# A two-block transformer kernel: three score rows in shared banks, finer semaphore counts, constants made on the chip, column spreads as transposes

### What does this kernel compute?

```python
def first_block_in_short(x):
    h = rms_norm(x, attn_norm_w)
    z = h @ w_in                                # pool input, queries, keys, values, gates
    o = g0 * o_compressed + g1 * o_selected + g2 * o_window     # each a masked softmax over scores
    y_attn = o @ w_attn_br
    y_pool = (pooled @ pool_w * pool_scale) @ w_pool_br
    merged = sigmoid(gate0) * y_pool + sigmoid(gate1) * y_attn
    x = x + merged @ w_o
    u = causal_conv3(rms_norm(x, ffn_norm_w) @ w_up)
    gate, val = split(u)
    return x + (silu(gate) * val) @ w_down
```

### What does the change do?

- The score rows of 128 and 256 columns share bank 0, with one mask matmul of 256 columns for both, and their exponentials wait for the second maximum; the rows of 384 and 512 columns lie in banks 1 and 2. The three groups of transposes now have a bank each (4, 3, 5), and each waits for the low part of its own group of the unit before.
- The merge makes the four small pooling products after the fifth of eight steps of its first sum, into four banks, and splits them ahead of the gates; the second weight split of VectorE moves behind the sums of its step.
- The down projection's first item no longer waits for the whole hidden layer, but part by part (8, 16, 22 tiles).
- The epsilons of the norm are set by VectorE and not loaded; a first square root of ScalarE on them stands ahead of the first squares, and ScalarE's wait for the other constants moves behind the four roots.
- Columns are spread over partitions with transposes in place of products with the identity.

```diff
     ach = Chain("act_own")
 
 
-    CON_K = 16 * 3
+    CON_K = 16 * 2
     CON2, CON3, CON4 = CON_K + 16, CON_K + 16 * 2, CON_K + 16 * 5
     got_con = sem("got_con")
 
...
     def spread(pe, out, col):
 
         for t in range(TT):
-            mm = pe.matmul(out[:, P * t:P * t + P], col(t), ident[:, :], start=True, stop=True)
+            mm = pe.transpose(out[:, P * t:P * t + P], col(t), ident[:, :])
         return mm
 
     H = (hh, hl)
...
             pe.wait_ge(n_inv, self.c["inv"] + 2 * h + 2)
             out = bank[(self.a, self.b)[h] + 1]
             for t in range(2 * h, 2 * h + 2):
-                mm = pe.matmul(out[:, P * t:P * t + P], rrn[:, t:t + 1].to_broadcast([P, P]), ident[:, :],
-                               start=True, stop=True)
+                mm = pe.transpose(out[:, P * t:P * t + P], rrn[:, t:t + 1].to_broadcast([P, P]), ident[:, :])
             mm.then_inc(n_spread, 1)
 
         def left(self):
...
         @block.scalar
         def _(act):
             act.dma_start(ident[:, :], con[:, CCOL["ident"]:CCOL["ident"] + 128]).then_inc(got_con, 16)
-            act.dma_start(eps[:, :], con[:, CCOL["eps1"]:CCOL["eps1"] + 2]).then_inc(got_con, 16)
             act.dma_start(parm[:, :], par).then_inc(got_con, 16)
             act.sem_inc(g_sig, AHEAD)
+            act.wait_ge(x_root, 1)
+            ach(act, act.activation(rtx[:, 0:1], eps[:, 0:1], ACT.Sqrt))
             for t in range(TT):
                 act.wait_ge(got_x[t], 16)
                 ach(act, act.activation(sqx[:, :], xr[:, t, :], ACT.Square, accum_out=ssx[:, t:t + 1]))
-                if t == 0:
-                    act.wait_ge(got_con, CON_K)
                 act.activation(rtx[:, t:t + 1], ssx[:, t:t + 1], ACT.Sqrt, bias=eps[:, 0:1],
                                scale=1.0 / D).then_inc(x_root, 1)
+            act.wait_ge(got_con, CON_K)
             act.activation(identr[:, :], ident[:, :], ACT.Copy)
             act.wait_ge(w_first, 16)
             act.activation(whi[:, 0, 0:4, :], wraw[:, 0, 0:4, :], ACT.Copy).then_inc(w_first, 1)
...
         def _(dve):
             for early in (g_pool, g_full, g_low, f_act, f_low, e_prod, e_low):
                 dve.sem_inc(early, AHEAD)
+            dve.memset(eps[:, 0:1], EPS1)
+            dve.memset(eps[:, 1:2], EPS2).then_inc(x_root, 1)
             for t in range(TT):
-                dve.wait_ge(x_root, t + 1)
+                dve.wait_ge(x_root, t + 2)
                 dch(dve, dve.reciprocal(rrx[:, t:t + 1], rtx[:, t:t + 1]))
                 dve.tensor_scalar(xn[:, t, :], xr[:, t, :], rrx[:, t:t + 1], None, ALU.mult).then_inc(x_norm, 1)
             dve.wait_ge(w_first, 17)
...
     o_half, o_out, o_high, o_low = sem("o_half"), sem("o_out"), sem("o_high"), sem("o_low")
     UNITS = 4 * (NH // 2)
     POFF = [0, 128, 384, 768]
+    S_BANK, S_OFF, T_BANK = (0, 0, 1, 2), (0, P, 0, 0), (4, 3, 5)
+
+    def score_rows(i):
+        return bank[S_BANK[i]][:, S_OFF[i]:S_OFF[i] + P * (i + 1)]
 
 
 
...
                 pe.wait_ge(q_lo, p + 1)
             for i in range(TT):
                 wd = P * (i + 1)
-                if u:
+                if u and i:
                     pe.wait_ge(p_exp, 4 * (u - 1) + i + 1)
+                elif u:
+                    pe.wait_ge(p_exp, 4 * (u - 1) + 2)
                 for part in (kdh, kdl):
-                    pe.matmul(bank[i][:, 0:wd], qs[:, p % 2, e, P * i:P * i + P], part[:, b, p // 4, 0:wd],
-                              start=(part is kdh), stop=False)
-                pe.matmul(bank[i][:, P * i:wd], identr[:, :], caus[:, :], start=False, stop=True).then_inc(s_done, 1)
+                    pe.matmul(score_rows(i), qs[:, p % 2, e, P * i:P * i + P], part[:, b, p // 4, 0:wd],
+                              start=(part is kdh and i != 1), stop=False, skip_group_check=True)
+                if i == 1:
+                    pe.matmul(bank[0][:, :].rearrange("p (a n) -> p a n", a=2)[:, :, 0:P], identr[:, :],
+                              caus[:, :].unsqueeze(1).to_broadcast([P, 2, P]),
+                              start=False, stop=True, skip_group_check=True).then_inc(s_done, 2)
+                elif i > 1:
+                    pe.matmul(score_rows(i)[:, P * i:wd], identr[:, :], caus[:, :], start=False, stop=True,
+                              skip_group_check=True).then_inc(s_done, 1)
 
         GROUPS = (((0, 0), (2, P)), ((1, 0),), ((3, 0),))
 
         def turn(pe, u, n):
 
             pe.wait_ge(p_scaled, 4 * u + (2 * n + 3 if n < 1 else n + 2))
-            if u or n == 2:
-                pe.wait_ge(t_low, 3 * u - 2 if n == 0 else 3 * u if n == 1 else 3 * u + 2)
+            if u:
+                pe.wait_ge(t_low, 3 * u - 2 + n)
             if n == 0 and u - 1 in TURN_AT:
                 pe.wait_ge(c_turn, 2 * TURN_AT[u - 1] + 2)
-            if u == 0 and n == 1:
+            if u == 0 and n == 2:
                 pe.wait_ge(c_cell, 8)
             for i, c0 in GROUPS[n]:
                 for j in range(i + 1):
-                    mm = pe.transpose(bank[4 + (n > 0)][:, c0 + P * j:c0 + P * j + P],
+                    mm = pe.transpose(bank[T_BANK[n]][:, c0 + P * j:c0 + P * j + P],
                                       pr[:, u % 2, POFF[i] + P * j:POFF[i] + P * j + P], ident[:, :])
             mm.then_inc(t_done, 1)
 
...
 
         def turned(n):
 
-            return [(bank[4 + (n > 0)][:, c0:c0 + P * (i + 1)].rearrange("p (j q) -> p j q", j=i + 1),
+            return [(bank[T_BANK[n]][:, c0:c0 + P * (i + 1)].rearrange("p (j q) -> p j q", j=i + 1),
                      (slice(None), slice(0, i + 1), slice(P * i, P * i + P))) for i, c0 in GROUPS[n]]
 
         @block.scalar
         def _(act):
             def expo(u, i):
                 wd = P * (i + 1)
-                act.wait_ge(s_max, 4 * u + i + 1)
-                act.activation(pr[:, u % 2, POFF[i]:POFF[i] + wd], bank[i][:, 0:wd], ACT.Exp,
+                act.wait_ge(s_max, 4 * u + max(i, 1) + 1)
+                act.activation(pr[:, u % 2, POFF[i]:POFF[i] + wd], score_rows(i), ACT.Exp,
                                bias=nm[:, u % 2, i:i + 1], accum_out=sm[:, u % 2, i:i + 1]).then_inc(p_exp, 1)
 
             def queries_high(p):
...
                     dve.wait_ge(p_exp, 4 * (u - 1))
                 for i in range(TT):
                     dve.wait_ge(s_done, 4 * u + i + 1)
-                    dve.tensor_reduce(nm[:, u % 2, i:i + 1], bank[i][:, 0:P * (i + 1)], AX, ALU.max,
+                    dve.tensor_reduce(nm[:, u % 2, i:i + 1], score_rows(i), AX, ALU.max,
                                       negate=True).then_inc(s_max, 1)
 
             def scaled(u):
...
     def block1_merge():
 
 
-        n0 = new_items(2 * MI)
+        n0, m0 = new_items(2 * MI), new_tiles(0)
 
         @block.sync
         def _(sp):
...
                 a, b = n0 + 2 * i, n0 + 2 * i + 1
                 if i == 0:
                     pe.wait_ge(p_exp, 4 * UNITS)
-                elif i == 1:
-                    pe.wait_ge(t_low, 3 * UNITS)
-                    pe.wait_ge(o_out, NH)
-                else:
+                elif i > 1:
                     pe.wait_ge(g_pool, AHEAD + 2 * (i - 1))
                 item_ready(pe, a)
                 if i == 0:
                     for k in range(KT):
                         pe.wait_ge(o_low, k + 1)
+                        if k == 5:
+                            pe.wait_ge(p_landed, 48)
+                            pe.wait_ge(t_low, 3 * UNITS)
+                            for g in range(4):
+                                if g == 2:
+                                    pe.wait_ge(o_out, NH)
+                                    pe.wait_ge(drained, m0)
+                                pe.matmul(bank[4 + g][:, :], pw[:, g, :], pm[:, g, :], start=True, stop=True) \
+                                    .then_inc(p_mm, 1)
                         for t in range(2):
                             mm = passes(pe, bank[c + t][:, :], (whi[:, a % 2, k, P * t:P * t + P],
                                                                 wlo[:, a % 2, k, P * t:P * t + P]),
...
                 else:
                     for t in range(2):
                         tile_of(pe, a, t, bank[c + t][:, :], (oh, ol)).then_inc(tiles, 1)
-                if i == 0:
-                    pe.wait_ge(p_landed, 48)
-                    pe.wait_ge(t_low, 3 * UNITS)
-                    for g in range(4):
-                        if g >= 2:
-                            pe.wait_ge(p_out, g - 1)
-                        pe.matmul(bank[4 + g % 2][:, :], pw[:, g, :], pm[:, g, :], start=True, stop=True) \
-                            .then_inc(p_mm, 1)
                 item_ready(pe, b)
                 pe.wait_ge(p_out, 4)
                 if i >= 2:
...
         @block.scalar
         def _(act):
             for i in range(MI):
+                if i == 0:
+                    act.wait_ge(o_low, KT)
+                    for g in range(4):
```

(16 more changed lines are left out.)

### What does the profiler show before the change?

One profiled execution on the slowest core, in us unless ns is written; L12 is line 12 of the kernel. 1 busy time (PEld: TensorE's weight loads), 2 busy tenths in 40 slices (PEclk: granted clock), 3 DMA queues, 4 the chain that ended last, 5 costly groups with the idle time before them and its releaser, 6 DMA issues.

```text
span 1719.7 us, 23807 instructions
## 1 busy us (share of the span) xinstructions
PE 1624.5 (94%) x8846; PEld 1380.2 (80%) x8846; DVE 1023.6 (60%) x1772; ACT 834.2 (49%) x1598; POOL 95.4 (6%) x159
## 2 busy tenths in 40 slices
PE   7998999998989899999899999999999998999988
PEld 6987787787678888887689889878887787888877
DVE  5656886776354655555323633598575465648873
ACT  6545665664342455554212312487544463436763
POOL 0321310000000000000000000000000010000000
PEclk9997999999999899999999999999999998999999
DMA  6531111121343233332222223201213121221111
GB/s 187 154 99 37 43 66 52 44 68 63 128 135 98 74 98 98 97 96 80 66 91 91 87 85 104 74 26 50 75 51 98 50 70 53 82 86 56 44 49 50
DMA packets 149105, 135.62 MB, mean 79 GB/s; under 512 B 9216, under 2 KB 143104, under 8 KB 149008
## 3 DMA queue, kind: packets, MB, share of 16 engines
q1 hardware_dynamic: 143744, 120.04, 22.7%
q0 software_dynamic: 4544, 13.67, 2.4%
q10 hardware_dynamic: 720, 0.60, 0.1%
HBM read 124.07 MB, written 7.34 MB: 76 GB/s over the span
## 4 chain that ended last, share of the span: by engine, by line
PE 76%; DVE 13%; ACT 6%; issue 5%; DMA 1%; POOL 0%; ACTq 0%; DVEq 0%
PE bank L291 21%; PE bank L292 20%; PE bank L293 20%; DVE wlo L284 2%; PE bank L1218 2%; PE bank L1232 2%; PE bank L1201 2%; ACT whi L277 1%; DVE ptl L1387 1%; PE bank L2751 1%; PE bank L1235 1%; PE bank L2052 1%; ACT pr L3168 1%; DVE nm L1370 1%; PE bank L2079 1%
## 5 line engine op out<-in xcount | busy, mean ns | idle before, releaser
L291 PE MATMUL bank<-hh,whi 128*128 128x512 f32 (+3 forms) x1208 | 465.9, 386 | 13.5 <-DVE wlo L284 5.6
L293 PE MATMUL bank<-hh,wlo 128*128 128x512 f32 (+3 forms) x1208 | 455.9, 377 | 0.0
L292 PE MATMUL bank<-hl,whi 128*128 128x512 f32 (+3 forms) x1208 | 455.9, 377 | 0.0
L277 ACT ACTIVATE whi<-wraw 128x2048 fp32r<-128x2048 f32 x111 | 212.1, 1912 | 304.9 <-PE bank L293 304.9
L284 DVE TENSOR_TENSOR wlo<-wraw,whi 128x2048 fp32r<-128x2048 f32 x111 | 254.7, 2294 | 170.5 <-ACT whi L277 169.7
L291 PEld LDWEIGHTS bank<-hh,whi 128*128 128x128 f32 (+2 forms) x1208 | 230.5, 191 | 56.5 <-issue 6.8
L293 PEld LDWEIGHTS bank<-hh,wlo 128*128 128x128 f32 (+2 forms) x1208 | 230.2, 191 | 43.8
L292 PEld LDWEIGHTS bank<-hl,whi 128*128 128x128 f32 (+2 forms) x1208 | 230.6, 191 | 38.4 <-issue 0.2
L1387 DVE TENSOR_TENSOR ptl<-bank,pth 128x128 fp32r<-128x128 f32 (+3 forms) x128 | 56.8, 485 | 66.2 <-ACT pth L1294 64.8
L291 PE MATMUL bank<-ah,whi 128*128 128x512 f32 (+1 forms) x240 | 87.8, 366 | 2.8 <-DVE al L3291 1.5
L291 PE MATMUL bank<-yh,whi 128*128 128x512 f32 (+1 forms) x220 | 79.3, 360 | 6.7 <-DVE yl L1711 6.7
(11 more groups left out here) (411 smaller groups left out, 3101.7 us busy)
## 6 DMA issues: line engine op xcount, KB each, us to landing
wraw<-in_w_in_a_dram SPq DMA_DIRECT2D x52, 512.0 KB, 4.4
wraw<-in_w_up_dram SPq DMA_DIRECT2D x42, 512.0 KB, 4.6
wraw<-in_w_in_dram SPq DMA_DIRECT2D x34, 512.0 KB, 4.5
wraw<-in_w_in_c_dram SPq DMA_DIRECT2D x18, 512.0 KB, 4.6
wraw<-in_w_down_dram SPq DMA_DIRECT2D x16, 512.0 KB, 4.0
wraw<-in_w_out_a_dram SPq DMA_DIRECT2D x16, 512.0 KB, 4.0
aside<-stage POOLq DMA_DIRECT2D x20, 256.0 KB, 2.3
wraw<-in_w_attn_br_dram SPq DMA_DIRECT2D x8, 512.0 KB, 4.5
```

What stands on the lines that cost most here:

```text
L277: act.activation(whi[:, p], wraw[:, p], ACT.Copy).then_inc(w_hi_done, 1)
L291: pe.matmul(out, ws[0], hs[0], start=first, stop=False)
L292: pe.matmul(out, ws[0], hs[1], start=False, stop=False)
L293: return pe.matmul(out, ws[1], hs[0], start=False, stop=last)
```

### How fast was the old version?

| what | before |
|---|---|
| median of 3 (lowest to highest) | 1717.18 us (1714.91 to 1717.18) |
| profiled execution's own time | 1721.71 us |
| span of the profiled execution | 1719.7 us |
| TensorE matmul busy (PE) | 1624.5 us, 94% of the span |
| VectorE busy (DVE) | 1023.6 us, 60% |
| ScalarE busy (ACT) | 834.2 us, 49% |
| share of TensorE in the chain that ended last | 76% |
| granted TensorE clock, mean | 0.974 of full speed |

### Did it help?

Faster: a run takes 2.3% less time than it did.

| | before | changed |
|---|---|---|
| median of 3 runs (lowest to highest) | 1717.18 us (1714.91 to 1717.18) | 1677.0 us (1673.8 to 1682.46) |
| ratio to before, 95% interval | | 0.9772 (0.9746 to 0.9799) |
| span of the profiled execution | 1719.7 us | 1680.5 us |
| TensorE matmul busy | 1624.5 us | 1603.0 us |
| granted TensorE clock, mean | 0.974 | 0.981 |

A forecast was written before the change was run, and what follows sets the result against it. TensorE was taken as the bound, busy 1624.5 of 1719.7 us. Gains summed to 23.6 us, less 3 us for returning waits: 1717.2 - 20.6, about 1696.5 us, range 1690 to 1706 us.

The forecast's parts named there:

- Attention, forecast 6 us for waits: Attention: TensorE stands 14.8 us ahead of the transposes, 10.9 for low parts holding a shared bank; separate banks gain 6 us.
- 1.5 us for the masks: Attention: one mask matmul less in each of 32 units gains 1.5 us.
- Merge, forecast 6 us: Merge: waits of 1.8 and 1.7 us for pooled parts and 2.6 us for the next weights go; 6 us.
- Down projection, forecast 6.4 us: Start of the down projection: 8 tiles are ready long before, so the 6.7 us wait goes; counted as 6.4 us.
- Start, forecast 2.7 us: Kernel start: parameter wait and table load leave ScalarE's chain; 2.7 of 4.2 us counted, first product from 18.48 to about 15.8.
- Spreads, forecast 1 us: Column spreads: identity product takes 302 ns, transpose 284; some fifty of them are worth about 1 us.
- 3 us taken off for waits that come back elsewhere: Whole kernel: 3 us subtracted from the 23.6 us sum of gains because removed waits may reappear elsewhere.
- The fear of the first row's exponentials: Attention: exponentials await the second row's maximum, values wait 0.9 us more in 32 units; costs 29 us, about 1722; slower: 0.02.

### Why was the prediction wrong?

The direction and the places were as forecast; the size was half. The main cause of the 40 us is that TensorE waits less for VectorE, and runs less at half its clock behind such waits. The largest single wait is the attention's on a shared bank: with only that wait put back, the kernel took 1686.2 us in place of 1677.0, and its attention 319.7 us in place of 303.9 to 311.0.

The step that failed is the price of a wait. The forecast took the idle time that the rows show for the whole of it, and put slow matmuls at half the clock at nothing, without a reason. By estimate (length of a stretch times what its mean granted clock lacks to 1.00, or slow matmuls against the same ones at full clock) the half clock makes some 10 of the 18.6 us by which the gain between the two traces, 39.2 us, exceeds the forecast 20.6: 3.4 us in the attention, 1.7 in the merge, 1.6 at the down projection, and 3.4 in two stretches for which it had no wait (between the output projection and the norm, and ahead of the second block's state space part). Not all of it need be the change's: with the same code the attention lost 5 to 13 us to the clock in five traces, and 12 before. The other runs point the same way: the mean granted clock was 0.976 to 0.982 in fourteen runs of the kernel before and 0.984 in the two unprofiled ones of the changed kernel.

- **Attention, forecast 6 us for waits and 1.5 us for the masks; 12.5 us measured, of which some 9 are left at like clock.** Like clock means that a stretch's length is multiplied by its mean granted clock: 321.0 us at 0.963 and 308.5 at 0.972 give 309 and 300. The forecast took the 10.9 us of idle time at the transposes as the whole wait, and took off almost half for waits that come back at the values. Both sizes were too small. The wait stood in 30 of 32 units, and in 20 of them less than a tenth of a microsecond was idle by the records, since the record of the short matmul ahead outlasts its real hold on the engine (0.22 against 0.06 us). Measured from start to start, the time to the transposes fell by 17.3 us: from 17.9 to 4.4 us behind the last mask matmul, and by 3.8 us in the last two units. What came back was 9.3 us: 6.0 at the values (4.0 of it idle), 2.5 at the queries and 0.8 at the compressed branch. So some 8 us of waits are left where 6 were forecast, and the clock, at nothing in the forecast, gave 3.4. The masks' 1.5 us are not refuted: with two mask matmuls in place of one the ratio to before was the same, 0.9772, but at like clock the attention took 2 to 4 us more.
- **Merge, forecast 6 us; 9.2 us measured.** The mechanism was right, the size off. In the stretch whose pooling products were moved 4.0 us were gained where 3.5 were forecast; no run undoes that move alone. The order of VectorE's sums gave 4.5 us where 2.6 were forecast: with that order undone alone the stretch took 20.7 us in place of 16.3. Most of the part left out was the half clock behind the wait: four products took 4.4 us before and 2.7 us after. The last 0.6 us (weight products 361 to 409, counted in order from 1 to 2052) are not shown to come from the change: the stretch took 38.4 us before and, with the clock, 34.5 to 38.4 in six traces of the changed order.
- **Down projection, forecast 6.4 us; 8.5 us measured.** Again the 6.7 us of idle time were counted, and the half clock behind them was not. With the full wait back TensorE ran at a granted clock of 0.50 for 13 matmuls; with the wait back and TensorE kept busy by unused products it stayed at 1.00, and the stretch took 10.4 us in place of 12.9.
- **Start, forecast 2.7 us; 3.9 us measured.** With the old start back the first product began at 17.4 in place of 14.6 us, and 13.8 to 14.9 is what equal code gives, so 2.5 to 4.7 us fit. The forecast lies inside; that it was too small is not shown.
- **Spreads, forecast 1 us.** The step compared the mean of one record with that of one transpose, 302 with 284 ns, and overlooked that a float32 product is two records. The count is 104 before and 52 after, and TensorE's time on them falls by 7.5 us; but only part of that is seen in the end. The stretch that has most of them takes 32.0 us with products and 29.9 us with transposes in every trace, and the last stretch, at the same clock, 1.2 to 1.4 us more with products.
- **3 us taken off for waits that come back elsewhere.** Outside the stretches that the change touches nothing of the kind is seen: the two traces run in step within 0.1 us there (products 1 to 121 and 877 to 1461), though seven traces with the change took 389.6 to 392.2 us for the second of these, and from product 1516 to 2052 they differ by 0.4 us. What came back, came back inside the attention, and is in its 12.5 us.

The fear of the first row's exponentials, which wait for the second maximum, didn't come true: from start to start the values waited 6.0 us more in all, in 10 units and the last one, and not 0.9 us in each of 32.

Two differences go with the clock. Between the output projection and the norm (products 489 to 505), 12.7 us before and 10.9 after, the stretch took 9.8 to 10.1 us at a granted clock of 1.00, 10.9 at 0.84 and 12.7 at 0.73 in the eight traces. The first part of the second block's inputs (1461 to 1481), 19.7 before and 18.1 after, took 18.0 to 18.1 us at 0.91 in five traces and 19.6 to 19.7 at 0.83 in three. Left open is why the clock falls in one execution and not in another of the same code.

### What carries over to other kernels?

Read a wait of TensorE from start to start of its instructions and from the end of what releases it, not from the idle column: a start that follows the releaser by the same 0.15 us in unit after unit is a wait, even where the row shows none. Price a long wait of TensorE with the slow matmuls behind it, here 1.6 to 2.4 us behind waits of 2.6 and 6.7 us. Compare stretches of two traces at like clock: five traces of the same attention code, 303.9 to 311.0 us long, came to 298 to 300 us when each length was multiplied by its mean granted clock. And in a chain that crosses engines, put the instruction that frees a buffer for a transfer ahead of work that only the step after next needs.

### What did the runs show of the hardware?

- In eight traces each wait of TensorE of 2.6 to 6.7 us behind the first product had a granted clock of 0.50 at its end or within 3 us behind it; waits of 2.6 and 6.7 us led to 6 to 13 matmuls at half the clock. A pause of 0.8 us after 6.1 us of unused products left it at 1.00.
- Behind a shorter wait the same code can go either way: one of 2.0 us in the up projection is in all eight traces; in four the granted clock fell to 0.50 behind it and the up projection (products 505 to 872) took 238.3 us, in four it stayed at 1.00 and the same stretch took 236.7 us.
- A product in float32 of a 128x128 block with the identity is two matmul records, a transpose of the same block is one: 12 spreads took 2.84 us as products and 1.47 us as transposes.
- One mask matmul of 256 columns in place of two of 128 shortened a unit's score matmuls at full clock from 1.69 to 1.58 us.
